# Two groups of the gate's linear half computed by tokens from split weights, then transposed, instead of by columns in f32

### What is the reference?

```python
def conv_ffn(x, g_norm, w_up, w_conv, b_conv, w_down, prev):
    T = x.shape[1]
    u = rmsnorm(x, g_norm) @ w_up
    a = u[..., :D_FF]
    val = u[..., D_FF:]
    ext = jnp.concatenate([prev.astype(a.dtype), a], axis=1)
    acc = b_conv
    for i in range(CONV_WIDTH):
        acc = acc + w_conv[i] * ext[:, i:i + T]
    h = jax.nn.gelu(acc.astype(jnp.float32)) * val.astype(jnp.float32)
    return h.astype(x.dtype) @ w_down, ext[:, -(CONV_WIDTH - 1):]
```

### What was edited?

In the second layer, groups 1 and 3 of the unconvolved half are no longer made as "v" but as "b": four split blocks with weights laid out as those of "a", three passes of 512 columns each, by tokens, into a bank. ScalarE copies the bank to a_sb, and TensorE transposes it into the bank of v(j); this step is the new item "V", which stands after the first block of d(j-1). GELU, product and high part of the group move with "V". The number of weight bytes is the same; eight more blocks pass through whi and wlo. The first layer keeps its order.

```diff
--- before.py
+++ after.py
@@ -59,7 +59,11 @@
     return [(g * per, per, n * P) for g in range(KT // per)]
 
 
-def ffn_items():
+
+TURNED = (1, 3)
+
+
+def ffn_items(turned_groups):
 
 
     def a(j):
@@ -70,7 +74,7 @@
         f0, n = group(j)
         out = []
         for i in range(n):
-            out.append(("v", f0 + i))
+            out.append(("b", j, i) if j in turned_groups else ("v", f0 + i))
             out += [("T", t) for at, t in turned if at == i]
         return out
 
@@ -84,13 +88,14 @@
         seq += a(j + 1) + v(j, ((1, j + 1),))
         if j == FG - 2:
             seq += v(FG - 1)
-        seq += d(j - 1)
+        downs = d(j - 1)
+        seq += downs[:1] + ([("V", j)] if j in turned_groups else []) + downs[1:]
     return seq + [("e", c, g) for c in range(2) for g in range((FT - ENDS) // 2)]
 
 
 
 ENDS = 4 * (FG - 2)
-FSEQ = ffn_items()
+FSEQS = (ffn_items(()), ffn_items(TURNED))
 IN_HALVES = ((0, 0), (0, 1), (1, 0), (1, 1), (0, 2), (0, 3), (1, 2), (1, 3))
 OUT_ORDER = ((0, 0), (0, 1), (1, 0), (0, 2), (0, 3), (1, 1), (1, 2), (1, 3))
 
@@ -100,7 +105,7 @@
 
 def stage_blocks(kind):
 
-    ffn = [i for i in FSEQ if i[0] in "avde"]
+    ffn = [i for i in FSEQS[kind != "A"] if i[0] in "abvde"]
     if kind == "A":
         return ([("wk", g) for g in range(4)] + [("wq", g) for g in range(4)] + [("wv", c, g) for c, g in BY_COLUMN]
                 + [("wo", c, g) for c, g in BY_COLUMN] + [("out", c, g) for c, g in OUT_ORDER] + ffn)
@@ -194,7 +199,7 @@
             order.add("norm", (r, "x"), 1)
             order.add("xs", (r, "x"), 2)
             order.add("ffn", r, 1)
-            for what, *at in FSEQ:
+            for what, *at in FSEQS[kind != "A"]:
                 if what == "X":
                     new("xT", 1)
                 elif what == "T":
@@ -207,6 +212,16 @@
                         ends("a", j)
                     else:
                         goes_on()
+                elif what == "b":
+                    j, g = at
+                    if g == 0:
+                        new("b", j, full=False)
+                    if g == 3:
+                        ends("b", j)
+                    else:
+                        goes_on()
+                elif what == "V":
+                    new("v", at[0])
                 elif what == "v":
                     f0, n = group(at[0] // 4)
                     if at[0] == f0:
@@ -619,6 +634,8 @@
             layer = 0 if kind == "A" else 1
             if what == "a":
                 return A[f"a{layer}"][at[0] * 4 + at[1]]
+            if what == "b":
+                return A["b1"][TURNED.index(at[0]) * 4 + at[1]]
             if what == "e":
                 return A[f"e{layer}"][at[0] * (FT - ENDS) // 2 + at[1]]
             return A[f"{what}{layer}"][at[0]]
@@ -759,7 +776,7 @@
             def ffn(r, b0):
                 out, b = {}, b0
                 wait = in_halves((r, "x"))
-                for what, *at in FSEQ:
+                for what, *at in FSEQS[RUNS[r][0] != "A"]:
                     if what == "X":
                         copied(pe, USE[r, "out" if RUNS[r][0] == "A" else "ob", 1])
                         turn(USE[r, "xT", 1], x[:, cut(1)])
@@ -769,7 +786,17 @@
                         copied(pe, USE[r, "a", j])
                         turn(USE[r, "T", j], a_sb[:, j % 2, :], group(j)[1])
                         continue
-                    if what == "a":
+                    if what == "V":
+                        j = at[0]
+                        copied(pe, USE[r, "b", j])
+                        turn(USE[r, "v", j], a_sb[:, j % 2, :])
+                        continue
+                    if what == "b":
+                        j, g = at
+                        if g == 0:
+                            out["b"] = take(USE[r, "b", j])
+                        split_block(b, 2 * g, 2, HALF, [(out["b"], *side(0))])
+                    elif what == "a":
                         j, g = at
                         if g == 0:
                             out["a", j] = take(USE[r, "a", j])
@@ -1221,8 +1248,18 @@
                 nn = AT["norm", (r, "x")]
                 rstd = nst[:, nn, 5:6]
                 last = "out" if layer == 0 else "ob"
+
+                def gated(j):
+                    f0, m = group(j)
+                    if j > 1:
+                        copied(act, USE[r, "v", j - 2])
+                    act.wait_ge(conv_ready, FT * n + f0 + m)
+                    a(gel[:, j % 2, 0:m, :], acc[:, j % 2, 0:m, :], ACT.Gelu_apprx_tanh).then_inc(gelu_ready, 1)
+                    copied(act, USE[r, "v", j])
+                    a(hb[:, 0, f0:f0 + m, :], hid[:, j % 2, 0:m, :], ACT.Copy).then_inc(f_high, 1)
+
                 b = b0
-                for what, *at in FSEQ:
+                for what, *at in FSEQS[layer]:
                     if what == "X":
                         prep(b)
                         high(USE[r, "xT", 1], 0, 1)
@@ -1249,6 +1286,16 @@
                             a(acc[:, j % 2, i, :].rearrange("p (s t) -> p s t", s=2), ext[:, j % 2, i, :, 0:TS], ACT.Identity,
                               scale=par[:, at0:at0 + 1], bias=par[:, at0 + 3 * FT:at0 + 3 * FT + 1]).then_inc(tap_ready, 1)
                         continue
+                    if what == "V":
+                        gated(at[0])
+                        continue
+                    if what == "b" and at[1] == 3:
+
+                        j = at[0]
+                        u = USE[r, "b", j]
+                        full(act, u)
+                        full(act, USE[r, "T", j])
+                        freed(a(a_sb[:, j % 2, :], bank(u), ACT.Copy), u)
                     ends = what == "a" and at[1] == len(a_blocks(at[0])) - 1
                     if not ends:
                         prep(b)
@@ -1261,19 +1308,15 @@
                         full(act, u)
                         if j > 1:
                             full(act, USE[r, "T", j - 2])
+                        if layer and j - 2 in TURNED:
+                            full(act, USE[r, "v", j - 2])
                         act.wait_ge(rstd_ready, nn + 1)
                         freed(a(a_sb[:, j % 2, 0:m * P], bank(u)[:, 0:m * P], ACT.Copy, scale=rstd), u)
                         prep(b)
                     elif what == "v":
                         j, i = divmod(at[0], 4)
-                        f0, m = group(j)
-                        if i == m - 1:
-                            if j > 1:
-                                copied(act, USE[r, "v", j - 2])
-                            act.wait_ge(conv_ready, FT * n + f0 + m)
-                            a(gel[:, j % 2, 0:m, :], acc[:, j % 2, 0:m, :], ACT.Gelu_apprx_tanh).then_inc(gelu_ready, 1)
-                            copied(act, USE[r, "v", j])
-                            a(hb[:, 0, f0:f0 + m, :], hid[:, j % 2, 0:m, :], ACT.Copy).then_inc(f_high, 1)
+                        if i == group(j)[1] - 1:
+                            gated(j)
                             if j == FG - 1:
                                 act.preload_act_table_set(LN_EXP)
                     b += 1
@@ -1624,7 +1667,21 @@
                 carried = layer == 0 and r >= FAST_RUNS and w > 0
                 own.link(v.memset(ext[:, :, :, 0, 0:2], 0.0))
                 b, nn = b0, AT["norm", (r, "x")]
-                for what, *at in FSEQ:
+
+                def gated(j):
+                    f0, m = group(j)
+                    dve.wait_ge(gelu_ready, FG * n + j + 1)
+                    if j > 1:
+                        dve.wait_ge(f_split, FG * n + j - 1)
+                    u = USE[r, "v", j]
+                    full(dve, u)
+                    freed(v.tensor_tensor(hid[:, j % 2, 0:m, :], bank(u)[:, 0:m * P].rearrange("p (f t) -> p f t", f=m),
+                                          gel[:, j % 2, 0:m, :], ALU.mult), u)
+
+                for what, *at in FSEQS[layer]:
+                    if what == "V":
+                        gated(at[0])
+                        continue
                     if what == "X":
                         prep(b)
                         freed(scaled(USE[r, "xT", 1], 1, gain, xf), USE[r, "xT", 1])
@@ -1672,15 +1729,8 @@
                     prep(b)
                     if what == "v":
                         j, i = divmod(at[0], 4)
-                        f0, m = group(j)
-                        if i == m - 1:
-                            dve.wait_ge(gelu_ready, FG * n + j + 1)
-                            if j > 1:
-                                dve.wait_ge(f_split, FG * n + j - 1)
-                            u = USE[r, "v", j]
-                            full(dve, u)
-                            freed(v.tensor_tensor(hid[:, j % 2, 0:m, :], bank(u)[:, 0:m * P].rearrange("p (f t) -> p f t", f=m),
-                                                  gel[:, j % 2, 0:m, :], ALU.mult), u)
+                        if i == group(j)[1] - 1:
+                            gated(j)
```

(1 more changed line is left out.)

### Where does the old version spend its time?

One profiled execution on the slowest core, in us unless ns is written; L12 is line 12 of the kernel. 1 busy time (PEld: TensorE's weight loads), 2 busy tenths in 40 slices (PEclk: granted clock), 3 DMA queues, 4 the chain that ended last, 5 costly groups with the idle time before them and its releaser, 6 DMA issues.

```text
span 420.6 us, 5877 instructions; the slowest of 8 cores (416.0 to 420.6 us)
## 1 busy us (share of the span) xinstructions
PE 402.9 (96%) x2173; PEld 328.5 (78%) x2173; DVE 263.3 (63%) x398; ACT 252.3 (60%) x388; POOL 47.7 (11%) x77
## 2 busy tenths in 40 slices
PE   7997999999989999999999999999999999999992
PEld 6875787778847698898999775765768888899981
DVE  3636771334366867767644988557787777764673
ACT  4569534244575687766555765567467676764572
POOL 3820005000003201101012000001000110101110
PEclk9998999999999999999999999999999999999997
DMA  7999996313067999999999999999989899999401
GB/s 184 272 334 333 342 300 245 101 50 101 0 199 231 303 330 334 340 332 311 324 335 336 332 315 308 335 315 326 288 304 319 277 331 321 329 337 328 152 6 55
DMA packets 31861, 111.63 MB, mean 265 GB/s; under 512 B 3888, under 2 KB 3912, under 8 KB 31824
## 3 DMA queue, kind: packets, MB, share of 16 engines
q1 hardware_dynamic: 29808, 105.16, 77.1%
q0 software_dynamic: 1872, 5.75, 4.6%
q10 hardware_dynamic: 144, 0.26, 0.2%
HBM read 109.28 MB, written 1.88 MB: 264 GB/s over the span
## 4 chain that ended last, share of the span: by engine, by line
PE 78%; DMA 8%; DVE 6%; ACT 4%; SPq 2%; issue 1%; ACTq 0%; DVEq 0%
PE banks L789 19%; PE banks L716 10%; PE banks L718 10%; PE banks L717 10%; PE banks L729 7%; PE banks L824 4%; PE banks L823 4%; PE banks L822 4%; DMA xraw<-in_x 4%; DMA wraw<-in_ob 4%; DVE wlo L603 3%; PE banks L735 3%; ACT whi L1186 1%; PE banks L938 1%; PE banks L1106 1%
## 5 line engine op out<-in xcount | busy, mean ns | idle before, releaser
L603 DVE TENSOR_TENSOR wlo<-wraw,whi 128x1024 fp32r<-128x1024 f32 x131 | 159.0, 1242 | 85.3 <-ACT whi L1186 79.4
L1186 ACT ACTIVATE whi<-wraw 128x1024 fp32r<-128x1024 f32 x131 | 134.7, 1052 | 50.2 <-PE banks L718 35.3
L789 PE MATMUL banks<-xf,wraw 128*128 128x128 f32 x704 | 82.2, 275 | 0.0
L789 PEld LDWEIGHTS banks<-xf,wraw 128*128 128x128 f32 x704 | 80.9, 192 | 0.7
L716 PE MATMUL banks<-whi,xh 128*128 128x512 f32 (+1 forms) x184 | 76.0, 413 | 1.1 <-DVE wlo L603 0.9
L718 PE MATMUL banks<-whi,xh 128*128 128x512 f32 (+1 forms) x184 | 71.3, 388 | 0.0
L717 PE MATMUL banks<-wlo,xh 128*128 128x512 f32 (+1 forms) x184 | 71.3, 388 | 0.0
L716 PEld LDWEIGHTS banks<-whi,xh 128*128 128x128 f32 x184 | 35.0, 190 | 10.5 <-issue 2.6
L717 PEld LDWEIGHTS banks<-wlo,xh 128*128 128x128 f32 x184 | 35.1, 191 | 8.3 <-issue 1.6
L718 PEld LDWEIGHTS banks<-whi,xh 128*128 128x128 f32 x184 | 34.9, 190 | 7.8
L729 PE MATMUL banks<-wraw,xf 128*128 128x512 f32 x80 | 37.0, 595 | 0.1
(11 more groups left out here) (249 smaller groups left out, 430.3 us busy)
## 6 DMA issues: line engine op xcount, KB each, us to landing
wraw<-in_a SPq DMA_DIRECT2D x44, 512.0 KB, 10.6
wraw<-in_v SPq DMA_DIRECT2D x44, 512.0 KB, 11.2
wraw<-in_d SPq DMA_DIRECT2D x32, 512.0 KB, 9.8
wraw<-in_e SPq DMA_DIRECT2D x12, 512.0 KB, 12.1
wraw<-in_wv SPq DMA_DIRECT2D x8, 512.0 KB, 23.7
wraw<-in_wo SPq DMA_DIRECT2D x8, 512.0 KB, 19.5
wraw<-in_out SPq DMA_DIRECT2D x8, 512.0 KB, 10.4
wraw<-in_ka SPq DMA_DIRECT2D x8, 512.0 KB, 13.3
```

The costliest lines, as they stand in the source:

```text
L603: ve.tensor_tensor(wlo[:, s, :], wraw[:, b % NRAW, :], fb(whi[:, s, :]), ALU.subtract).then_inc(w_split, 1)
L789: ins = mm(out["v"][:, cut(i, P)], wraw[:, b % NRAW, cut(k, P)], xf[:, k, :], start=(k == 0), stop=(k == KT - 1))
L1186: a(whi[:, s % NSP, :], wraw[:, c % NRAW, :], ACT.Copy).then_inc(w_high, 1)
```

### What were the times without the change?

| what | value |
|---|---|
| median of 3 runs | 422.94 us (422.75 to 441.01) |
| the profiled execution's own time | 422.61 us |
| its span, slowest core | 420.6 us (all cores 416.0 to 420.6 us) |
| PE busy | 402.9 us, 96% of the span |
| DVE busy | 263.3 us, 63% |
| ACT busy | 252.3 us, 60% |
| HBM read | 109.28 MB, 264 GB/s over the span |
| chain that ended last | PE 78%, DMA 8%, DVE 6%, ACT 4% |
| chain, L789 (the plain f32 matmuls) | 19% |
| second layer's feed-forward, from its first "a" matmul | about 303 us to the end |

### What was predicted before the run?

TensorE, busy in 96% of the span, was taken as the bound. Stalls less savings gave plus 4.7 us in group 1 and plus 2.7 us in group 3, 7.4 us taken as 7: 430 us, range 423.5 to 435 us.

### Did it help?

Slower: a run takes 2.0% more time than it did.

The changed kernel took 431.46 and 431.92 us against 422.75, 422.94 and 423.01 us before: 8.7 us more. The ratio is 1.020, with a 95% interval of 1.0153 to 1.0248. The forecast was 430 us, 423.5 to 435. (Executions in which two or more cores of a die ran at a lower clock for a long stretch took 438 us and more, with and without the change; they are left out of every comparison of times here.)

What follows compares the result with a forecast made beforehand.

Steps and rivals of the forecast that it cites:

- The saving of 1.1 us a group: TensorE, groups 1 and 3: 24 split passes and a transpose replace 7.1 us of v tiles, 2.2 us saved in all.
- The first wait: Group 1, first b block: ScalarE finishes group 0 before splitting; high and low parts take 2.2 us, stalling TensorE about 2.7 us.
- The losses by group: Net of the 1.1 us saving each: group 1 loses 4.7 us, group 3 loses 2.7 us.
- 1.2 us on the copy of b: Group 1: the taps of group 2 hold back the copy of b about 1.2 us beyond the first d block.
- The wait ahead of a(3): End of group 1: GELU, product and high part delay the splits of a(3) by about 2 us.
- 3.8 us of waits: Group 3, starting with the engines in step: about 3.8 us of stalls, less 1.1 us saved, plus 2.7 us.
- The forecast's own sum: Both groups together: +7.4 us over the kernel before, of which 7 us was taken.
- The strongest case against the forecast: Splits keep ahead and copies find gaps, so the 2.2 us saving stays and the kernel ends at 420.7 us.

### Why was the prediction right, and which of its terms were missing or wrong?

- **The cause of the outcome.** TensorE waits for split weight blocks in the two groups that are now made by tokens. The change costs 8.7 us. With the splitting of their weights (b) left out and all else kept, the kernel took 420.1 us, 0.9 us less than the kernel before took beside it. With the splitting kept and the copy and transposes left out, the two groups took as long as in the changed kernel (23.60 against 23.62 us from the start of a(2) to that of a(3), 21.45 against 21.45 us from a(4) to a(5), each on cores without the low clock).
- **The saving of 1.1 us a group** (7.1 us of plain f32 against 5.6 us of three passes and 0.43 us of transposes) was right: without the splits group 3 went from 18.70 to 17.61 us. In group 1 it was used up by a wait of 0.92 us for the copy of b.
- **The first wait**, forecast as 2.7 us because ScalarE finishes the previous group only when TensorE already wants the first b block, was 2.90 us. The forecast read that from the kernel before: the rows of the two engines lay at the same time, and only the absence of a demand hid it.
- **The losses by group**, forecast as 4.7 and 2.7 us, were 4.5 us on the core whose clock stayed up and 2.75 us. Within group 1 the forecast put 1.2 us on the copy of b; TensorE did not wait ahead of those transposes there, but 0.49 us behind them; ahead of them it waited in group 3, 1.07 us. The wait ahead of a(3), forecast as about 2 us, was 1.63 us. So these two terms were too large and the first a little too small, and that the sum of the group came within 0.2 us is in part luck: the waits in the rows add up to 5.0 us, where by the distances 5.6 us were lost and 1.1 saved, since each restart costs a little more than the idle time in its row. For group 3 the forecast gave only a total, 3.8 us of waits.
- **The term that was missing**: the granted clock. After the wait of 2.90 us seven of eight cores ran at 1.2 GHz for some eight passes (0.43 us apart in place of 0.23), which costs 1.4 us: 25.01 against 23.62 us. The forecast's own sum was 7.4 us, rounded down to 7 without a reason; 7.4 and 1.4 are the 8.7 us measured, nearly to the tenth.
- **Why there was no slack.** From ScalarE's first split for b(1) at 334.67 us to its first for a(3) at 350.96 us pass 16.3 us. Of these ScalarE was busy for about 12.1 us and waited for VectorE or TensorE for 4.1 us (0.32, 1.88, 0.30 and 1.64 us). On core 2, without the low clock, the same stretch took 14.9 us, again 12.1 us of them busy. TensorE's own work on the same eight blocks, 48 passes at 0.23 us and two sets of transposes, is about 12 us. ScalarE alone is busy for as long as TensorE needs, so there is nothing to make up for its waits, and TensorE comes to wait too. Before the change, 7.1 of every 18.7 us needed no split block, and those waits fell into that time: TensorE's only idle time between a(2) and a(5) was 0.16 to 0.19 us ahead of a(3).
- **What in it was order and what was quantity.** With GELU, product and high part of the two groups moved behind the splits of the down projection, the two groups took 1.8 us less each, but a(3) took 1.0 us more in return: 6.1 us lost by these distances, 5.2 us by the total time (interval 3.4 to 7.0), in place of 8.7. With only the chain of the group before moved behind the splits for b(1), the wait of 2.90 us fell to 0.34 us and returned as 1.43 and 1.42 us, and the kernel lost 7.5 and 8.9 us. With both moves the loss was 5.0 and 6.9 us. So part of it is the place of the chain. The larger part stayed in every order that was tried, and it went when the eight extra splits went; that no order and no number of buffers would do better is not shown.
- **The strongest case against the forecast**, that the splits keep ahead and the kernel gets 2.2 us faster, needs the four blocks in hand to cover the convolution and the GELU chain. Four blocks are 5.6 us of TensorE's work, and the waits of 2.90, 0.49 and 1.63 us in group 1 show that they did not.
- The Trainium skill, "Perfetto Trace Analysis", section "Optimization Strategy", says that the same gap coming back on the engine that should be saturated can mean too few buffers for the next tile. The trace has such a gap, 1.63 and 1.62 us before a(3) and a(5), and moving the GELU chain in the list took it away from both places with the number of buffers unchanged, though 0.79 us came back inside a(3). So here the order had part in it; more than four split blocks were not tried.

### What carries over to other kernels?

When cheaper matmuls need operands that other engines prepare, add up those engines' work, with their waits for each other, over the stretch in which the new operands are used, and set it against TensorE's work in that stretch; shares of the whole span (61% and 63% here) hide that the stretch has no slack. Plain work that needs no preparation is also the time in which the preparing engines catch up, and taking it away costs that too. Where two in-order engines pass a chain back and forth, put the chain behind the preparation that the next stage waits for, and look for the wait one stage further on. Compare distances within one core where the cores are out of step by more than the effect.

### What did the runs show of the hardware that was not expected?

- One wait of 2.90 us on TensorE was followed by passes at 0.43 us in place of 0.23 us, on seven of eight cores, for 1.4 us of lost time; the eighth core had the same wait and kept its clock, and with copy and transposes left out the same wait (2.88 to 2.92 us) was followed by the low clock on one core of eight only. What decides it the runs do not show. With the same passes and no such wait the clock was 1.00 on all eight.
- Shorter waits can be followed by the low clock too. In group 3, behind waits of 1.07 and 0.49 us, it came on two cores of the changed kernel, and on three cores of the kernel with both moves, some 50 us after the place where it had been avoided.
- What the low clock costs depends on what comes next. Where a wait of 1.6 us for split blocks followed, the group took 21.45 us with and without it; where that wait had been moved away, it took 21.26 us with it and 19.67 us without.
- A wait that the profile puts down to "issue" (1.62 us, twice) was a wait for VectorE's low part of the next weights: it vanished when the work ahead of that instruction was moved.
- Taking 0.4 us of transposes out of TensorE in each group changed the length of the groups by no more than 0.05 us: here the splitting engines set the pace, and TensorE's own time was free.
